# Placing the conditioning blocks inside the projections, the samples' tile at the head of the mix, and each expert pair finished before the next

## The chip, the cores and the metric

The kernel runs on one core of a Trainium2 chip. A core has a matrix engine (TensorE, PE in the profile), a vector engine (VectorE, DVE), an activation engine (ScalarE, ACT), GpSimd (POOL) and SyncE (SP), which here only issues DMAs. The engines run on their own and meet at semaphores. The metric is the device time of one launch in microseconds (us), the median of three timed runs.

## The reference, cut to what matters

One layer of a decoder on 512 prompt tokens and 8 x 4 sample tokens, width 1024, all in float32.

```
mod = silu(c) @ w_ada + b_ada                      # c: 1 + 8 rows, w_ada 1024 x 6144 (12 blocks of 512 columns)
sh1, sc1, gt1, sh2, sc2, gt2 = split(mod, 6)
h = rmsnorm(x, norm1_g) * (1 + sc1) + sh1
gate_b, gate_c, v_in, u = split(h @ w_in)          # four blocks of 512 columns
y_conv = gate_b * conv3(gate_c * v_in)
y_ssm  = S5(u): g = gelu(y); g * sigmoid(g @ w_glu + b_glu)
x = x + gt1 * (concat(rmsnorm(y_conv), rmsnorm(y_ssm)) @ w_out)
h = rmsnorm(x, norm2_g) * (1 + sc2) + sh2
# router: the best of 4 groups, then the best 2 of its 8 experts, weights w_k
x = x + gt2 * sum_k w_k * (silu(h @ w_gate[e_k]) * (h @ w_up[e_k])) @ w_down[e_k]     # 32 experts
y = rmsnorm(x, final_norm_g)
```

The last states of the convolution and of S5 are outputs too.

## The kernel before, in words

**One order by hand.** `bank_jobs` lists every use of the eight PSUM banks in the order in which PE fills them; PE opens job n once job n - 8 has been emptied by ACT ("a") or DVE ("v"). A name like `zc` (f, h) is one filling of a bank: `zu`, `zc`, `zv`, `zb` are the four blocks of the input projection, eight fillings each (four groups of 128 features, two halves of 272 tokens), `ada` c is block c of the conditioning product, `Y`/`YT` the S5 outputs and their transposes, `ss` sums of squares for the norms of the two halves, `gl` the gate's product, `mc`/`ms` (i, h) token tile i and column half h of the output projection over the convolution's and the state model's features, `m4` the 32 sample tokens' tile for all of that at once, `hT` the transposes of a tile of the second norm's output, `rl` its router logits.

**Weights.** SP streams w_ada, w_in, w_glu and w_out in blocks of 2 MB through three buffers of 16 KB a partition (`STREAM`, line 73). The block for a buffer is issued when PE has done the last job on the block that was there (`last_job_of`). Conditioning blocks 0 to 3 (needed for the first norm) come first, then the four of w_in, then conditioning blocks 4 to 9, w_glu, w_out. Blocks 10 and 11 are loaded apart (line 459) and multiplied within the mix, after the router products of tiles 3 and 4.

**A conditioning block** (`ada`, line 1403): 8 x 4 matmuls whose stationary operand has 9 columns (one for each row of c), the four quarters of the 512 columns into four partition groups of a bank. DVE adds the bias in four steps of 9 x 128 (`ada_rows`, line 948); the first four are turned by 16 transposes (line 1453). Blocks 4 to 9 go by DVE and GpSimd through a table in HBM, and back broadcast over the partitions (`gates`); ACT waits with emptying `Y` for those stores.

**The mix** (line 1588): tiles 0 to 3, then the samples' tile. Per tile: `mc` scaled by ACT, `ms` added by DVE, the gate and the residual (`x1_ready`), squares on ACT, the power on GpSimd, the second norm on DVE (`h2_ready`), transposes on PE, copies on ACT, router product on PE, bias on DVE. When the last tile's logits are in, DVE picks the experts.

**The experts.** 32 experts in 16 pairs, 3 MB each (two halves of gate/up of 1 MB, two of down of 512 KB), in five slots. SP loads expert 0 when `ada` 10 is done, 1 and 2 when `x1` is complete, 3 after the last `h2`, 4 after the last conditioning row has been stored; then expert k's gate/up when the gate/up product of pair (k - 5) // 2 is done and its down part when that pair's down product is done, all in one queue (`load_rest`, line 446). PE in turn c (line 1714): gate/up of pair c, transposes of the hidden rows of pair c - 1, transposes of the gathered tokens of pair c + 1, index product for c + 3, down product of pair c - 1. GpSimd gathers each pair's tokens by index and scatters its outputs.

**The tail.** The two expert rows of every token come back from HBM in five tiles (line 505). ACT scales the first by its weight (line 854), DVE adds the second, multiplies with the gate and adds `x1` (`add_up`), ACT squares, GpSimd takes the power; then ACT and GpSimd (lines 861 and 643) write the last norm of tiles 0 to 2 and DVE (line 1371) that of tiles 3 and 4.

## Time and profile before

| | us |
|---|---|
| median of 3 runs | 683.15 (681.45 to 684.49) |
| the profiled execution | 685.54 |
| its span in the trace | 683.2 |
| PE busy | 514.9 (75%) |
| DVE busy | 284.9 (42%) |
| ACT busy | 117.6 (17%) |
| GpSimd busy | 97.6 (14%) |
| moved by DMA | 168.21 MB |
| mean granted clock of TensorE | 0.884 of 2.4 GHz |

The span is cut by hand into stages in the prediction: input and conditioning (0 to 46), projections (46 to 187), conditioning again (187 to 214), S5 output and gate (214 to 256), mix (256 to 347), choice of experts (347 to 374), experts (374 to 643), tail. A busy share says how full an engine is in the mean; which engine sets a stage's length is read from the waits in it. A row of a timeline has the start in us, the duration in us, the engine, the line, the operation, what it writes and reads, how many instructions were merged, and in brackets the idle time ahead of it and what ended that. PE counts each float32 matmul as two records.

### The profile page before, as it was taken

The numbers are of one execution on the slowest core, as the hardware profiler recorded it, in microseconds if no ns is written. First come the engines' busy times: TensorE is split into PE (matmuls) and PEld (weight loads), VectorE is DVE, ScalarE is ACT, GpSimd is POOL, SyncE is SP. The second block draws the span as 40 slices with busy tenths as digits, with TensorE's granted clock in tenths as the row PEclk, the third lists the DMA queues.
The fourth block names the chain that finished last, engine by engine and source line by source line (L and its number), as shares of the span: only waits on it lengthen the run. The fifth ranks groups of instructions, "written<-read, shape, count | busy, mean of one in ns | idle before, by whom it ended". The sixth has DMA issues, their size and how long they took to land.

```text
span 683.2 us, 8768 instructions
## 1 busy us (share of the span) xinstructions
PE 514.9 (75%) x3444; PEld 310.8 (45%) x3444; DVE 284.9 (42%) x629; ACT 117.6 (17%) x205; POOL 97.6 (14%) x123
## 2 busy tenths in 40 slices
PE   0669999999947999998732997887878788867200
PEld 0558888888836885454431432332223232222000
DVE  6579748977223412444573131222121212110196
ACT  4511531000010421221211010001010100000151
POOL 4020020001000321100112011111010101100156
PEclk9879999999999889999965998999898989999755
DMA  8892342304099780010199869999999999994333
GB/s 290 375 269 111 125 45 27 124 4 127 0 381 417 245 312 0 1 61 32 39 406 369 343 267 418 414 415 409 410 399 413 383 411 386 418 403 163 147 156 131
DMA packets 31517, 168.21 MB, mean 246 GB/s; under 512 B 6475, under 2 KB 6683, under 8 KB 20123
## 3 DMA queue, kind: packets, MB, share of 16 engines
q1 hardware_dynamic: 24004, 149.94, 55.8%
q0 software_dynamic: 7472, 17.71, 8.5%
q8 instruction: 27, 0.44, 0.4%
q14 instruction: 14, 0.11, 0.0%
HBM read 161.13 MB, written 13.18 MB: 255 GB/s over the span
## 4 chain that ended last, share of the span: by engine, by line
PE 56%; DMA 24%; DVE 8%; SPq 4%; POOL 3%; issue 3%; ACT 2%; DVEq 0%; POOLq 0%; ACTq 0%
PE bank L1428 17%; DMA arena<-in_w_exp 17%; PE bank L1675 12%; PE bank L1566 7%; DMA arena<-in_w_ada 5%; PE bank L1704 5%; PE bank L1557 3%; PE bank L1412 2%; SPq L444 2%; DVE arena L894 2%; PE bank L1545 1%; PE bank L1658 1%; DMA arena<-h_rows,arena 1%; POOL arena L643 1%; DVE arena L903 1%
## 5 line engine op out<-in xcount | busy, mean ns | idle before, releaser
L1675 PE MATMUL bank<-arena 128*64 128x512 f32 x512 | 135.2, 688 | 49.7 <-DMA arena<-in_w_exp 47.7
L1428 PE MATMUL bank<-arena 128*128 128x272 f32 x512 | 119.6, 397 | 3.7 <-ACT arena L687 3.7
L1428 PEld LDWEIGHTS bank<-arena 128*128 128x128 f32 x512 | 98.3, 192 | 24.3 <-issue 3.8
L1675 PEld LDWEIGHTS bank<-arena 128*64 128x64 f32 x512 | 44.4, 157 | 139.0 <-issue 116.4
L894 DVE TENSOR_TENSOR arena<-arena 128x16 f32<-128x16 f32 (+11 forms) x196 | 94.5, 482 | 22.8 <-ACT arena L757 15.6
L1308 DVE COPY arena<-bank 128x256 f32<-128x256 f32 x16 | 6.8, 424 | 159.9 <-PE bank L1688 159.9
L1412 PE MATMUL bank<-arena 128*9 128x128 f32 x768 | 32.7, 346 | 35.5 <-DMA arena<-in_w_ada 31.5
L1704 PE MATMUL bank<-arena 128*64 128x512 f32 x256 | 58.2, 596 | 1.6 <-DVE arena L1308 1.6
L1566 PE MATMUL bank<-arena 128*128 128x512 f32 x128 | 58.0, 609 | 0.0
L623 POOL DMA_INDIRECT expert_rows<-arena x16 | 16.1, 1005 | 221.5 <-DVE arena L1316 188.9
L1412 PEld LDWEIGHTS bank<-arena 128*9 128x9 f32 x768 | 26.0, 114 | 41.1 <-issue 23.4
L1566 PEld LDWEIGHTS bank<-arena 128*128 128x128 f32 x128 | 24.4, 195 | 28.5 <-issue 28.1
L903 DVE SCALAR_TENSOR_TENSOR arena<-arena 128x16 f32<-128x16 f32 (+7 forms) x52 | 29.9, 575 | 17.4 <-POOL arena L522 11.1
L830 ACT ACTIVATE arena<-bank 128x256 f32<-128x256 f32 x16 | 6.2, 384 | 173.5 <-PE bank L1675 173.5
L814 ACT ACTIVATE arena<-bank 128x512 f32<-128x512 f32 x32 | 19.1, 597 | 78.8 <-PE bank L1704 53.1
L1704 PEld LDWEIGHTS bank<-arena 128*64 128x64 f32 x256 | 17.2, 137 | 29.8 <-issue 29.0
L1316 DVE COPY arena<-bank 128x512 f32<-128x512 f32 x16 | 11.1, 692 | 40.7 <-PE bank L1704 40.7
L967 DVE TENSOR_TENSOR arena<-bank,arena 9x128 f32<-9x128 f32 x48 | 13.6, 284 | 30.8 <-PE bank L1412 29.4
L1658 PE MATMUL bank<-arena 128*128 128x128 f32 x128 | 17.5, 282 | 7.7 <-DMA arena<-h_rows,arena 7.7
L613 POOL DMA_INDIRECT arena<-h_rows,arena x16 | 16.8, 1049 | 37.2 <-DVE arena L1284 24.0
L1658 PEld LDWEIGHTS bank<-arena 128*128 128x128 f32 x128 | 15.1, 146 | 8.6 <-issue 8.6
L1557 PE MATMUL bank<-arena 128*128 128x272 f32 x64 | 17.7, 444 | 0.0
(178 smaller groups left out, 468.7 us busy)
## 6 DMA issues: line engine op xcount, KB each, us to landing
arena<-in_w_exp SPq DMA_DIRECT2D x64, 1024.0 KB, 15.2
arena<-in_w_exp SPq DMA_DIRECT2D x64, 512.0 KB, 11.4
arena<-in_w_ada SPq DMA_DIRECT2D x12, 2048.0 KB, 12.3
arena<-in_w_in SPq DMA_DIRECT2D x4, 2048.0 KB, 13.1
arena<-in_w_out SPq DMA_DIRECT2D x2, 2048.0 KB, 9.8
arena<-expert_rows SPq DMA_DIRECT2D x4, 1024.0 KB, 7.9
arena<-in_x_prompt SPq DMA_DIRECT2D x4, 512.0 KB, 6.8
arena<-in_x_prompt POOLq DMA_DIRECT2D x4, 512.0 KB, 10.3
```

The source lines that it names most:

```text
L613: pool.indirect_dma_start(out=xg[c % 2], out_offset=None, in_=h2_d[:, :], in_offset=bass.IndirectOffsetOnAxis(ap=idx[:, c, 1:2], axis=0), ...
L623: pool.indirect_dma_start(out=y_d[:, :], in_=yo[c % 2], in_offset=None, out_offset=bass.IndirectOffsetOnAxis(ap=idx[:, c, 0:1], axis=0), b ...
L814: return nc.scalar.activation(out, src, ACT.Copy)
L894: link(V.tensor_tensor(out, a, b, op))
L903: link(V.scalar_tensor_tensor(out=out, in0=a, scalar=s, in1=b, op0=op0, op1=op1))
L1412: ins = mm(bk[32 * j:32 * j + ROWS, 0:QC], silT[:, k, :], w[:, k, QC * j:QC * (j + 1)], start=(k == 0), stop=(k == KT - 1))
L1428: ins = mm(bk[:, 0:HTOK], w[:, k, P * f:P * (f + 1)], hT[:, k, HTOK * h:HTOK * (h + 1)], start=(k == 0), stop=(k == KT - 1))
L1557: ins = mm(bk[:, 0:HTOK], w[:, k, P * m:P * (m + 1)], yT[:, k, HTOK * h:HTOK * (h + 1)], start=(k == 0), stop=(k == FT - 1))
L1566: ins = mm(bk[0:rows, :], src[:, k, t0:t0 + rows], wo[h][:, k0 + k, :], start=(k == 0), stop=(k == FT - 1))
L1658: ins = nc.tensor.transpose(banks[h // 4][:, P * (h % 4):P * (h % 4 + 1)], xg[c % 2][:, P * h:P * (h + 1)], ident)
L1675: ins = mm(out[CAP * e:CAP * (e + 1), :], x[:, 4 * h + kk, CAP * e:CAP * (e + 1)], slot[(2 * c + e) % NSLOT][h][:, kk, :], start=(h == 0 a ...
L1704: ins = mm(banks[6 + col][CAP * e:CAP * (e + 1), :], heT[c % 2][:, h, CAP * e:CAP * (e + 1)], slot[(2 * c + e) % NSLOT][2 + h][:, 512 * co ...
```

## The change

- **Conditioning blocks between the projections' runs.** `STREAM` becomes a table of (kind, block, buffer, job to wait for). Blocks 4 to 7 are multiplied after each of the four feature groups of `zc`, blocks 8 to 11 after each of those of `zv`; all eight pass through buffer 2, each issued when the one before is used up. ACT copies them raw, and DVE adds bias and gain once for all eight, between the convolution and `zb`.
- **A zero-padded stationary operand.** `silT` has 32 columns per k in place of 9, so that a block fills all 128 partitions; bias and gain rows are loaded broadcast to the quarters (16 DMAs of 512-byte pieces on SP, in place of 9 small ones). The first four blocks take one DVE step each for the bias, and four 128 x 128 transposes.
- **Squares summed early.** DVE adds the four groups of squared features (two steps), and PE's sums take 5 matmuls in place of 20, twice.
- **Samples' tile first.** `ORDER` is 4, 0, 1, 2, 3, and `OUT_SEQ` sets the mix's sequence.
- **Expert loads.** 0 and 1 are issued after the last `YT`, 2 and 3 when `x1` is complete, 4 after the last `h2`.
- **Pairs finished one by one.** In turn c PE does gate/up of c, tokens of c + 1, index product, hidden rows and down product of c. The turn after the last is gone.
- **Diagonal tail.** DVE builds ten 128 x 128 diagonal matrices of the weights; PE adds the two rows of each token as two matmuls over them, DVE multiplies with the gate out of PSUM and adds `x1`; all last norms are on DVE.

```
-STREAM = ([("ada", c) for c in range(4)] + [("in", c) for c in range(4)]
-          + [("ada", c) for c in range(4, 10)] + [("glu", 0), ("out", 0), ("out", 1)])
+STREAM = [("ada", 0, 0, None), ("ada", 1, 1, None), ("ada", 2, 2, None), ("ada", 3, 0, ("ada", 0)), ("in", 0, 1, ("ada", 1)),
+          ("ada", 4, 2, ("ada", 2)), ("in", 1, 0, ("ada", 3)), ("in", 2, 1, ("zu", (3, 1))), ("ada", 5, 2, ("ada", 4)),
+          ("ada", 6, 2, ("ada", 5)), ("ada", 7, 2, ("ada", 6)), ("in", 3, 0, ("zc", (3, 1))), ("ada", 8, 2, ("ada", 7)),
...
+                if kind == "ada" and c == 0:
+                    quarters(first_bias, t["b_ada"][:, 0:4 * 512], 4, row_in)
+                    quarters(g1_q, t["g1"], 2, row_in)
+                if kind == "ada" and c == 2:
+                    quarters(late_bias, t["b_ada"][:, 4 * 512:12 * 512], 8, late_row_in)
+                    quarters(g2_q, t["g2"], 2, late_row_in)
...
-            wait_full(sp, job("ada", 10))
-            load(0)
-            load_down(0)
+            for k in (0, 1):
+                load(k)
+                load_down(k)
             sp.wait_ge(x1_ready, 10)
-            for k in (1, 2):
+            for k in (2, 3):
...
-            for h in range(2):
-                act.wait_ge(mod_stored[h], 48)
...
+            def sum_squares(v):
+
+                tt(v[:, 0:2, :], v[:, 0:2, :], v[:, 2:4, :], ALU.add)
+                tt(v[:, 0, :], v[:, 0, :], v[:, 1, :], ALU.add)
+                dve.sem_inc(squares_summed, 1)
...
-                        ins = mm(bk[32 * j:32 * j + ROWS, 0:QC], silT[:, k, :], w[:, k, QC * j:QC * (j + 1)],
+                        ins = mm(bk[32 * j:32 * (j + 1), 0:QC], silT[:, k, :], w[:, k, QC * j:QC * (j + 1)],
...
-                for c in range(PAIRS + 1):
-                    if c < PAIRS:
-                        gate_up(p, c)
-                    if c >= 1:
-                        turn_he(p, c - 1)
+                for c in range(PAIRS):
+                    gate_up(p, c)
                     if c + 1 < PAIRS:
                         turn(p, c + 1)
                     if c + 3 < PAIRS:
                         find(p, c + 3)
-                    if c >= 1:
-                        down(p, c - 1)
+                    turn_he(p, c)
+                    down(p, c)
+
+            for i, (t0, rows) in enumerate(TILES):
+                pe.wait_ge(dg_ready, 2 * i + 2)
+                pe.wait_ge(y_in[i], 16)
...
+                for c in range(2):
+                    for h in range(2):
+                        out = banks[(2 * i + h) % 8][0:rows, :] if i < 4 else banks[0][rows * h:rows * (h + 1), :]
+                        ins = mm(out, dg[i][c][0:rows, 0:rows], y01[i][0:rows, c, 512 * h:512 * h + 512], start=(c == 0), stop=(c == 1))
```

On PE, from the S5 states to the S5 output, the program before has all conditioning blocks behind the projections (matmuls of 9 x 128 are a conditioning block, 32 to a block; 128x272 is a projection, 16 to a feature group):

```order
L1492 MATMUL bank<-arena 128x80 x32
L1503 MATMUL bank<-arena 64x80 x64
L1428 MATMUL bank<-arena 128x272 x192
L1412 MATMUL bank<-arena 9x128 x192
L1519 MATMUL bank<-arena 72x128 x8
```

and the changed one (L1400 is the projection, L1384 the conditioning block):

```order
L1466 MATMUL bank<-arena 128x80 x32
L1477 MATMUL bank<-arena 64x80 x64
L1400 MATMUL bank<-arena 128x272 x16
L1384 MATMUL bank<-arena 32x128 x32
...
L1400 MATMUL bank<-arena 128x272 x64
L1491 MATMUL bank<-arena 72x128 x8
```

The two middle rows stand there eight times in a row: eight blocks between the groups of `zc` and `zv`, none behind `zb`.

On PE at the end of the mix, the program before (L1566 the tiles' products, L1584 the samples' tile, L1600 transposes, L1615 router, L1412 conditioning, L1627 positions):

```order
L1566 MATMUL bank<-arena 128x512 x4
L1615 MATMUL bank<-arena 128x36 x8
L1584 MATMUL bank<-arena 32x512 x16
L1600 MATMUL bank<-arena 128x128 x8
L1615 MATMUL bank<-arena 128x36 x8
L1412 MATMUL bank<-arena 9x128 x32
L1600 MATMUL bank<-arena 128x32 x8
L1615 MATMUL bank<-arena 32x36 x8
L1412 MATMUL bank<-arena 9x128 x32
L1627 MATMUL bank<-arena 128x32 x20
```

and the changed one, from the second sum of squares (L1516) to the first router product, then its end (L1537 products, L1555 samples' tile, L1567 transposes, L1578 router, L1598 positions):

```order
L1516 MATMUL bank<-arena 32x1
L1555 MATMUL bank<-arena 32x512 x16
L1537 MATMUL bank<-arena 128x512 x12
L1567 MATMUL bank<-arena 128x32 x8
L1537 MATMUL bank<-arena 128x512 x4
L1578 MATMUL bank<-arena 32x36 x8
...
L1537 MATMUL bank<-arena 128x512 x12
L1567 MATMUL bank<-arena 128x128 x8
L1578 MATMUL bank<-arena 128x36 x8
L1567 MATMUL bank<-arena 128x128 x8
L1578 MATMUL bank<-arena 128x36 x8
L1598 MATMUL bank<-arena 128x32 x20
```

The samples' tile has moved from the end to the front, and the two conditioning blocks are gone.

On PE over the last pairs of experts, before (L1675 gate/up, L1688 hidden rows, L1658 tokens, L1704 down):

```order
L1675 MATMUL bank<-arena 64x512 x16
L1688 MATMUL bank<-arena 128x128 x2
L1704 MATMUL bank<-arena 64x512 x8
L1688 MATMUL bank<-arena 128x128 x2
L1696 REGISTER_ALU
L1704 MATMUL bank<-arena 64x512 x8
L1709 REGISTER_ALU
```

and after (L1646 gate/up, L1659 hidden rows, L1675 down, L1702 the diagonal products):

```order
L1646 MATMUL bank<-arena 64x512 x16
L1659 MATMUL bank<-arena 128x128 x2
L1667 REGISTER_ALU
L1675 MATMUL bank<-arena 64x512 x8
L1680 REGISTER_ALU
L1680 COMPARE_AND_BRANCH
L1702 MATMUL bank<-arena 128x512 x16
L1702 MATMUL bank<-arena 32x512 x4
```

One down product stands behind the last gate/up in place of two, and 20 matmuls follow the loop.

## Rows read from the trace of the kernel before

**Rows 1.** The page's slices of 17.08 us: granted clock and DMA share, in tenths

```profile
PEclk9879999999999889999965998999898989999755
DMA  8892342304099780010199869999999999994333
```

**Rows 2.** Timelines of DVE and PE, before the first projection

```profile
34.47 1.24 DVE L967 TENSOR_TENSOR arena<-bank,arena 9x128 f32<-9x128 f32 x4 [1.70 <-PE bank L1412]
...
46.03 4.27 PE L1428 MATMUL bank<-arena 128*128 128x272 f32 x10 [3.70 <-ACT arena L687]
```

**Rows 3.** PE's timeline, conditioning blocks 4 to 9

```profile
187.26 3.68 PE L1412 MATMUL bank<-arena 128*9 128x128 f32 x128
196.77 3.36 PE L1412 MATMUL bank<-arena 128*9 128x128 f32 x64 [5.83 <-DMA arena<-in_w_ada]
...
212.11 1.94 PE L1412 MATMUL bank<-arena 128*9 128x128 f32 x64 [1.72 <-DMA arena<-in_w_ada]
```

**Rows 4.** The loads of w_ada blocks; a piece of the chain; a costly group

```profile
DMA to landing us min/median/max: 7.5/12.3/22.1
99.14 88.21 PE bank L1428 x384
L1503 PE MATMUL bank<-arena 128*64 128x80 f32 x128 | 4.6, 233 | 0.7 <-ACT arena L728 0.7
```

**Rows 5.** Timelines of PE and ACT, from `YT` to the gate's products

```profile
232.47 6.14 PE L1545 MATMUL bank<-arena 128*128 128x1 f32 x40
238.55 17.67 PE L1557 MATMUL bank<-arena 128*128 128x272 f32 x64
238.31 0.66 ACT L752 ACTIVATE arena<-arena 128x544 f32<-128x544 f32 x1 [1.20 <-DVEq L1134]
```

**Rows 6.** Timelines of PE and DVE in the mix

```profile
256.06 10.46 PE L1566 MATMUL bank<-arena 128*128 128x512 f32 x24
266.36 3.97 PE L1545 MATMUL bank<-arena 128*128 128x1 f32 x40
321.94 3.60 PE L1566 MATMUL bank<-arena 128*128 128x512 f32 x8
327.17 3.64 PE L1584 MATMUL bank<-arena 128*32 128x512 f32 x32
325.57 0.75 DVE L1187 SCALAR_TENSOR_TENSOR arena<-bank,arena 128x512 f32<-128x512 f32 x1 [2.28 <-PE bank L1566]
347.03 0.18 DVE L1209 TENSOR_TENSOR arena<-bank,arena 32x36 f32<-32x36 f32 x1 [0.79 <-PE bank L1615]
```

**Rows 7.** Timelines of POOL, PE and SP, and one stretch's busy times

```profile
361.98 1.12 POOL L613 DMA_INDIRECT arena<-h_rows,arena  x1 [13.04 <-DVE arena L1284]
373.99 8.68 PE L1675 MATMUL bank<-arena 128*64 128x512 f32 x32 [1.17 <-DVE arena L1292]
414.15 9.08 PE L1675 MATMUL bank<-arena 128*64 128x512 f32 x32 [5.46 <-DMA arena<-in_w_exp]
619.49 8.78 PE L1675 MATMUL bank<-arena 128*64 128x512 f32 x32 [3.07 <-DMA arena<-in_w_exp]
396.89 0.80 SPq L444 DMA_DIRECT2D arena<-in_w_exp  x2
372.00:400.00 28.00, 26.00 (x138) 10.48 (x138) 7.51 (x20) 4.44 (x7) 3.67 (x4) 0.91 0.67 255
```

**Rows 8.** Timelines of PE, SP and DVE: the last down product and the tail

```profile
634.32 3.65 PE L1704 MATMUL bank<-arena 128*64 128x512 f32 x16 [1.13 <-DVE arena L1308]
643.12 2.46 SPq L505 DMA_DIRECT2D arena<-expert_rows  x5
655.59 1.23 DVE L1366 TENSOR_TENSOR arena<-arena 128x1024 f32<-128x1024 f32 x1
663.13 3.26 DVE L1366 TENSOR_TENSOR arena<-arena 128x1024 f32<-128x1024 f32 x1
676.89 1.27 DVE L1371 SCALAR_TENSOR_TENSOR arena<-arena 32x1024 f32<-32x1024 f32 x1 [0.70 <-POOL arena L522]
```

In the window row the columns are: the stretch, its length, busy us and instructions of PE, PEld, DVE, ACT and POOL, granted clock, DMA share, GB/s.

520 lines of the change are left out of this document (240 added, 280 removed).

## The prediction

> **What bounds the kernel now.** I read the slices first. DMA is busy nine tenths and more from 342 us to 615 (but for one slice of eight and one of six tenths) and little used from 51 to 188 and from 256 to 340 [rows 1]; in those two stretches PE works without a pause of note. So there are two programs: a front that PE bounds, and the experts, which the loading of 96 MB bounds. I then followed the waits stage by stage.
>
> The first projection starts at 46.03, after DVE's conditioning rows and ACT's scaling of h [rows 2]. PE is full until conditioning blocks 4 to 9: 187.26 to 214.05, in which six blocks take 26.8 us, where six times 1.94 would be 11.6; the rest is waiting for their loads and the half clock after the longer waits [rows 3]. The gate's products start at 238.55, as the last gelu (238.31) ends [rows 5]. The mix runs on PE from 256.06 to the last logits at 347.21 [rows 6]. The first gather is issued at 361.98, and gate/up of pair 0 runs 373.99 to 382.67. The DMA share of 372 to 400 is only 0.67: five slots are full, and expert 5's down part waits until 396.89, because pair 0's down product stands behind pair 1's gate/up. From pair 3 (414.15) to pair 15 (619.49) a pair takes 205.3 / 12 = 17.1 us, of which PE waits 3 to 5 for loads [rows 7]. The last down product ends at 637.97, the tail runs from 643.12 to 678.16, and 5 us of store and end follow [rows 8].
>
> **The change part by part.** Everything ahead of the experts counts in full: the 27 experts beyond the five slots can only be loaded once pair 0's gate/up is done, so the stream starts when the front ends.
>
> *(a) Input.* A conditioning block's bias is one DVE step in place of four that take 1.24 [rows 2]: some 1 us less ahead of blocks 1 to 3 and 0.9 behind the last, less 0.4 for a step that stays in each. Against it stand 16 small DMAs on SP (8 of them ahead of block 1) and 1 MB more to move. I take 1.5 us of gain, between 0 and 2.5; PE's transposes change from 16 small to four large ones, which costs nothing beside that.
>
> *(b) Projections.* The 26.8 us behind `zb` go. Eight blocks stand between `zc` and `zv` groups instead, 1.94 each at the full clock [rows 3]: 15.5. Each is issued as the one before is used up, and the shortest landing of such a load is 7.5 us, with nothing beside it. A feature group takes 88.21 / 384 x 32 = 7.35 [rows 4], so I expect a wait of about 0.3 with SP's step, seven times: 2.1. Block 8 is issued some 2 us behind a 2 MB w_in block and lands later: 2.5 more, and 1.0 for the clock that may fall. In sum 21.1, a gain of 5.7 (0 to 10). GpSimd's copies for T lie in the slices from 85 to 120 [rows 1], and block 5 is issued at about 107: if they overlap, it lands later, by some us at most. DVE's bias for all eight (two steps) and the convolution end well ahead of the last `zb`.
>
> *(b') 32 columns in place of 9.* Nothing in the trace loads 32. A matmul record with 9 columns takes 1.94 / 64 = 30 ns, one with 64 columns 4.6 / 128 = 36 ns [rows 3, 4]. The price is thus 0 to 0.4 us a block; I take 0, as 32 is nearer to 9. By the Trainium skill (TensorE: Matmul & The Clock Gate, LDWEIGHTS) a weight load takes columns / 1.2 ns, that is 26.7 in place of 7.5: an estimate of 1.2 us a block if nothing hid it, 15 for twelve. The row with 64 columns, load and matmul together 36 ns against the 53 of the rule, speaks against it.
>
> *(c) S5 output and gate.* The first squares take 6.14, but behind them PE waits for the last gelu anyway [rows 5]. What goes is the part of the first gate product that can now run early: 1.4 us (0 to 2.9). ACT no longer waits for the stores, which hid nothing on PE. The two DVE steps for the sum (2 us) lie under `Y`.
>
> *(d) Mix.* To the end of `ms31` PE took 256.06 to 325.54, 69.5. Out go 3.0 of the second squares (30 of 40 records at 0.1), tile 2's transposes (0.9) and a wait of 1.9; in come the samples' tile (3.64) and its transposes and router product (1.5); the products behind the squares ran some 2 us slow, which I count as gone: 67. The second squares now wait for gelu's chain plus two DVE steps, about 9.3 behind the last gate product, while PE has 10.3 of `mc` ahead of them. Behind `ms31` there were two chains in a row, 21.7 us, with a conditioning block in them [rows 6]. One is left: 2.2 for the last tile on DVE, then square, power, norm, transposes, copies and router. From `x1` to logits this takes 7.7 now for 32 tokens; with 128 I add 0.9: 10.8. In sum 91.2 becomes 77.7, a gain of 13.5 (8 to 18). What is late next is tile 3's own chain; the others have 10 us or more of products over them.
>
> *(e) First pair.* One conditioning row less on DVE: 0.85. The gather is issued at 361.98, while DMA is full of expert loads [rows 1]; after the change the loads are nearly through, since experts 0 and 1 are in long before and only 9 MB follow `x1`. From gather to gate/up 12.0 becomes about 8. Gain 4.8 (1 to 7).
>
> *(f) The stream.* From pair 0's end to the start of pair 15 it took 236.8 us [rows 7]. The idle third of 372 to 400 is 9 us. Now pair 0's down product follows its gate/up by 5.5 us, while SP still has 2 MB (5 us) in flight, so at most 1 or 2 us are idle. By 12 pairs at 17.1 the 26 1/3 experts need 225; I take 227, a gain of 10 (2 to 13). PE is not the bound: gate/up 8.8, tokens 1.0, index 0.3, hidden rows 0.4, about 1 for DVE's copy and down 3.6 make 15.1 of 17.1. The silu and product on ACT and DVE lie under the tokens' transposes.
>
> *(g) Last pair.* From gate/up's end (628.27) to the last down product's end 9.7 us pass; without pair 14's product it is 1 for silu, 0.4, 0.6 and 3.7 [rows 7, 8]: 5.7, a gain of 4 (2 to 5).
>
> *(h) Tail.* From issue to the last norm it takes 35.0 [rows 8]. After: first tile there after 4.9; four matmuls of 128x512 take 3.4 at the full clock (10.46 / 12 each [rows 6]) and some 2 more for tile 0, since PE comes out of idleness, as the 9.08 of a gate/up behind a wait shows. Then DVE: per tile two steps out of PSUM of 0.75 and one of 1.23, five times 2.8; 1.2 of waiting for PE; two norms of 1.3; 3.1 for the last square and power and 1.3 for the last norm: 22.3. In sum 32.7, a gain of 2.4 (-4 to 8). Here is the dearest unknown. A reason for more: DVE's sum took 3.26 in place of 1.23 while GpSimd multiplied [rows 8], and GpSimd multiplies no longer. The diagonals are built while the rows come in.
>
> **Sum.** 1.5 + 5.7 + 1.4 + 13.5 + 4.8 + 10 + 4 + 2.4 = 43.3 off the profiled span of 683.2: 639.9, or 642.2 by that execution's own 685.54. The median lies 2.4 below it; 683.15 - 43.3 = 639.9, so 640.
>
> **The rivals.**
> - *The stream keeps its pace and its hole* (12%). Slots, not order, set the pace: loads still wait for PE at the start, and (f) gives 2 in place of 10: 648. For it: DMA share above 0.9 all the way. Against it: the hole is at one place, in front of a wait for a down product.
> - *The tail's products at the half clock* (8%). Five tiles at 6.9 us with DVE idle between: PE ends 31 us after the first row is in, DVE needs 7 more, the tail takes 43: 650. For it: PE has nothing to do for 10 us before (637.97 to about 648). Against it: in the experts the clock is back within one gate/up.
> - *Blocks late in the projections* (5%). Landings like the median 12.3 and not 7.5 [rows 4]: seven waits of 5 us for the 5.6 counted, +29: 669. Against it: DMA is idle there [rows 1].
> - *Weight loads bound the blocks* (5%). Were 32 columns as dear as 64, 0.4 x 12 = 4.6 more: 645. The Trainium skill's rule above (TensorE: Matmul & The Clock Gate, LDWEIGHTS) would make it 655.
> - *Slower* (1%). Finishing each pair before the next leaves PE no work while hidden rows are made. If PE stays at 1.2 GHz through the loop, a pair takes twice 12.7 of matmuls (7.3 of gate/up, which is two down products of 3.65, and 5.4 of the rest) and 1 of waits, 26.4 in place of 17.1: 15 x 9.3 = 140 more, 780. It decides from a pair of 17.1 + 43.3 / 15 = 20 us. The granted clock of 0.91 in the loop's first stretch speaks against it.
> - *More than the sum* (9%): clock kept in the loop, (d) and (h) at their upper ends: 620 to 629.
>
> **How the numbers follow.** The forecast, all terms near my values, has 60%: 629 to 655 with the bounds above added as squares (about -9 and +14). That range takes in the first two rivals and the weight loads (25%). Left out are 5, 9 and 1%, some 15 to 20 in 100. Faster by over 0.5% (about what a measurement of this kernel can tell from no change) 98%, within it 1%, slower 1%.
>
> **What would show each step.** (a) First projection at 44 to 45. (b) `Y` at about 207, PE's idle time ahead of seven blocks under 0.5 and about 3 ahead of block 8; a block 1.9 us. (c) Last gate product at about 247. (d) Logits complete at about 325, transposes of tile 3 the only ones that wait over 2 us. (e) Gate/up of pair 0 at about 346. (f) DMA share above 0.9 from its end on, pair 15 at about 582. (g) 5.7 us to the last down product. (h) 33 us from the rows' load to the last norm, DVE full from the second tile on. I am wrong if DMA shows a hole in the loop after pair 1, if blocks wait over 3 us each, or if the tail's matmuls take 1.7 us each throughout.

## The result

The changed kernel takes 655.98 us (median of 4 runs, 654.28 to 665.56) beside 683.82 (681.45 to 685.48) for the kernel before in the same series: a ratio of 0.9587, 95% interval 0.9546 to 0.9628. That is 28 us faster. The forecast was 640, with a range of 629 to 655: the direction was right, the size was not, and the time lies 1 us above the range. The profiled execution took 654.28, with a span of 652.5 where the kernel before had 683.2. Ratios, here and below, are taken over the executions within 1.5% of the fastest of the same kernel, which leaves out the 665.56 here and, of e_front_split, the 660.98 that its trace is from.

The stages of the two traces, in us (in brackets the change that the prediction gave):

| stage | before | after | change |
|---|---|---|---|
| start to first projection (a) | 46.0 | 51.2 | +5.2 (-1.5) |
| to Y's start (b) | 167.9 | 164.4 | -3.5 (-5.7) |
| Y to first mix product (c) | 42.1 | 39.8 | -2.3 (-1.4) |
| mix to logits (d) | 91.1 | 81.0 | -10.1 (-13.5) |
| logits to gate/up of pair 0 (e) | 26.8 | 21.3 | -5.5 (-4.8) |
| gate/up of pair 0 itself | 8.7 | 9.7 | +1.0 |
| its end to pair 15's gate/up (f) | 236.8 | 229.2 | -7.6 (-10) |
| gate/up of pair 15 itself | 8.8 | 7.1 | -1.7 |
| to the last down product's end (g) | 9.7 | 5.9 | -3.8 (-4) |
| tail (h) | 35.0 | 33.0 | -2.0 (-2.4) |

These make 30.3 of the 30.7 us by which the spans differ.

### The profile page after: what moved, and what is told of

Its sections match the earlier page's. It is cut to its first block, busy times and chain, and to the rows that moved or that the text cites. A ratio compares the mean times of both kernels' runs of the same rounds, so it can differ in the third digit from the quotient of the medians.

```text
span 652.5 us, 8666 instructions
## 1 busy us (share of the span) xinstructions
PE 519.0 (80%) x3412; PEld 311.5 (48%) x3412; DVE 268.3 (41%) x603; ACT 111.7 (17%) x205; POOL 81.9 (13%) x117
## 4 chain that ended last, share of the span: by engine, by line
PE 49%; DMA 26%; SPq 11%; DVE 8%; issue 2%; POOL 1%; ACT 1%; DVEq 0%; POOLq 0%; ACTq 0%
DMA arena<-in_w_ada 11%; PE bank L1400 11%; DMA arena<-in_w_exp 10%; PE bank L1646 10%; PE bank L1537 7%; SPq L425 6%; SPq L417 5%; PE bank L1675 4%; PE bank L1384 3%; DMA arena<-in_w_in 3%; PE bank L1528 2%; PE bank L1702 2%; DVE arena L859 1%; PE bank L1629 1%; PE bank L1578 1%
## 5 line engine op out<-in xcount | busy, mean ns | idle before, releaser
L1646 PE MATMUL bank<-arena 128*64 128x512 f32 x512 | 126.2, 649 | 31.7 <-DMA arena<-in_w_exp 30.6
L1400 PE MATMUL bank<-arena 128*128 128x272 f32 x512 | 122.3, 400 | 3.9 <-DMA arena<-in_w_in 3.9
L1400 PEld LDWEIGHTS bank<-arena 128*128 128x128 f32 x512 | 98.0, 193 | 25.9 <-DMA arena<-in_w_in 4.2
L859 DVE TENSOR_TENSOR arena<-arena 128x16 f32<-128x16 f32 (+12 forms) x196 | 93.7, 478 | 23.6 <-ACT arena L728 13.7
L1646 PEld LDWEIGHTS bank<-arena 128*64 128x64 f32 x512 | 43.3, 149 | 113.3 <-issue 99.7
L1675 PE MATMUL bank<-arena 128*64 128x512 f32 x256 | 58.5, 597 | 11.8 <-DVE arena L1283 11.8
L1275 DVE TENSOR_TENSOR arena<-arena,bank 128x256 f32<-128x256 f32 x16 | 6.7, 422 | 142.6 <-ACT arena L814 142.6
L1537 PE MATMUL bank<-arena 128*128 128x512 f32 x128 | 56.7, 596 | 0.0
L1384 PE MATMUL bank<-arena 128*32 128x128 f32 x768 | 28.2, 310 | 34.0 <-DMA arena<-in_w_ada 31.5
L1384 PEld LDWEIGHTS bank<-arena 128*32 128x32 f32 x768 | 24.8, 126 | 37.9 <-issue 23.2
L1675 PEld LDWEIGHTS bank<-arena 128*64 128x64 f32 x256 | 19.6, 136 | 40.4 <-issue 37.9
L1537 PEld LDWEIGHTS bank<-arena 128*128 128x128 f32 x128 | 23.8, 190 | 27.8 <-issue 27.4
L1702 PE MATMUL bank<-arena 128*128 128x512 f32 (+1 forms) x40 | 18.7, 674 | 10.4 <-DMA arena<-expert_rows 10.4
L868 DVE SCALAR_TENSOR_TENSOR arena<-arena 128x16 f32<-128x16 f32 (+8 forms) x46 | 21.8, 474 | 10.5 <-POOL arena L490 9.1
L1629 PEld LDWEIGHTS bank<-arena 128*128 128x128 f32 x128 | 14.4, 146 | 15.3 <-issue 15.3
L1528 PE MATMUL bank<-arena 128*128 128x272 f32 x64 | 18.3, 444 | 2.2 <-ACT arena L723 2.2
L581 POOL DMA_INDIRECT arena<-h_rows,arena x16 | 16.8, 1050 | 21.1 <-DVE arena L1259 12.3
```

The source lines that it names most:

```text
L859: link(V.tensor_tensor(out, a, b, op))
L868: link(V.scalar_tensor_tensor(out=out, in0=a, scalar=s, in1=b, op0=op0, op1=op1))
L1384: ins = mm(bk[32 * j:32 * (j + 1), 0:QC], silT[:, k, :], w[:, k, QC * j:QC * (j + 1)], start=(k == 0), stop=(k == KT - 1))
L1400: ins = mm(bk[:, 0:HTOK], w[:, k, P * f:P * (f + 1)], hT[:, k, HTOK * h:HTOK * (h + 1)], start=(k == 0), stop=(k == KT - 1))
L1528: ins = mm(bk[:, 0:HTOK], w[:, k, P * m:P * (m + 1)], yT[:, k, HTOK * h:HTOK * (h + 1)], start=(k == 0), stop=(k == FT - 1))
L1537: ins = mm(bk[0:rows, :], src[:, k, t0:t0 + rows], wo[h][:, k0 + k, :], start=(k == 0), stop=(k == FT - 1))
```

## The profile after

The page's slices, each now 16.3 us (granted clock and DMA share in tenths, then GB/s), stand against [rows 1].

```profile
PEclk9977999999999979999955899999797979979786
DMA  8995037757598878010196499999999999994343
GB/s 293 331 303 224 1 131 74 256 200 303 177 248 30 224 288 341 0 41 32 38 383 258 161 396 414 414 416 417 417 416 416 419 412 416 415 416 201 119 181 137
```

The kernel before had

```profile
GB/s 290 375 269 111 125 45 27 124 4 127 0 381 417 245 312 0 1 61 32 39 406 369 343 267 418 414 415 409 410 399 413 383 411 386 418 403 163 147 156 131
```

The two slices of 343 and 267 GB/s behind the experts' start (376 to 410 us) are gone: from the slice at 392 us on the share is full at 412 to 419 GB/s. What is left of the hole lies ahead of that, 161 GB/s in the slice at 359 us and 396 in the next. In the granted clock, what is new is at the front, two slices of 7 tenths around the start of the first projection. Behind the mix there are two of 5 where there were one of 6 and one of 5. Slices of 7 tenths stand in the loop over the experts too, where before the lowest was 8; there the loads set the pace.

SyncE's and TensorE's timelines of the first 52 us (start, us, engine, line, what, count, and in brackets the idle time before it and who ended it), where before there was [rows 2]:

```profile
10.44 2.43 SPq L405 DMA_DIRECT2D arena<-in_w_ada  x2
12.91 6.93 SPq L398 DMA_DIRECT2D arena<-in_b_ada  x4
19.88 11.26 SPq L398 DMA_DIRECT2D arena<-in_g  x4
31.18 0.43 SPq L405 DMA_DIRECT2D arena<-in_w_ada  x1
...
42.27 3.55 PE L1384 MATMUL bank<-arena 128*32 128x128 f32 x64 [5.63 <-DMA arena<-in_w_ada]
46.63 0.66 PE L1427 MATMUL bank<-arena 128*128 128x128 f32 x4 [0.81 <-DVEq L921]
51.20 9.19 PE L1400 MATMUL bank<-arena 128*128 128x272 f32 x29 [3.92 <-DMA arena<-in_w_in]
```

Conditioning block 3 is issued at 31.18 behind 18 us of small loads, is waited for 5.6 us, and runs at the half clock (3.55 in place of 1.95). Where [rows 2] had ACT as the last to release the first projection, it is now the load of input block 0, by 0.2 us: ACT, where it is the last, ends the wait at 3.70.

TensorE's blocks between the feature pairs, for [rows 3], and the landing of w_ada's loads, for [rows 4]:

```profile
121.89 1.96 PE L1384 MATMUL bank<-arena 128*32 128x128 f32 x64
132.95 1.95 PE L1384 MATMUL bank<-arena 128*32 128x128 f32 x64 [1.57 <-DMA arena<-in_w_ada]
143.92 1.95 PE L1384 MATMUL bank<-arena 128*32 128x128 f32 x64 [1.49 <-DMA arena<-in_w_ada]
155.06 1.96 PE L1384 MATMUL bank<-arena 128*32 128x128 f32 x64 [1.65 <-DMA arena<-in_w_ada]
...
DMA to landing us min/median/max: 7.5/9.0/22.4
```

From the first squares to the gate, for [rows 5]:

```profile
234.06 1.15 PE L1516 MATMUL bank<-arena 128*128 128x1 f32 x10
235.13 0.73 PE L1528 MATMUL bank<-arena 128*128 128x272 f32 x2
236.88 1.27 PE L1528 MATMUL bank<-arena 128*128 128x272 f32 x2 [1.02 <-ACT arena L723]
238.74 1.27 PE L1528 MATMUL bank<-arena 128*128 128x272 f32 x2 [0.58 <-ACT arena L723]
240.58 15.02 PE L1528 MATMUL bank<-arena 128*128 128x272 f32 x58 [0.57 <-ACT arena L723]
```

The granted clock (third column from the end) over the gate's first products, before and then after:

```profile
238.50:240.50 2.00, 2.00 (x7) 1.54 (x6) 1.70 (x5) 1.75 (x2) 1.92 (x4) 0.50 1.00 426
242.50:244.50 2.00, 2.00 (x7) 1.50 (x6) 0.00 (x0) 0.49 (x1) 0.37 (x1) 0.59 1.03 434
```

```profile
240.50:242.50 2.00, 1.92 (x4) 1.51 (x5) 1.82 (x4) 1.80 (x3) 2.00 (x4) 0.50 0.95 385
242.50:244.50 2.00, 2.00 (x8) 1.55 (x7) 0.00 (x0) 0.00 (x0) 2.00 (x5) 0.73 1.05 436
```

The end of the mix and pair 0, for [rows 6, 7]: tile 2's router, tile 3's transposes and router, then the turn and gate/up of pair 0.

```profile
324.53 1.95 PE L1578 MATMUL bank<-arena 128*128 128x36 f32 x16 [0.84 <-ACT arena L754]
329.88 1.97 PE L1567 MATMUL bank<-arena 128*128 128x128 f32 x8 [3.40 <-DVE arena L1165]
332.58 3.60 PE L1578 MATMUL bank<-arena 128*128 128x36 f32 x16 [0.73 <-ACT arena L754]
...
354.67 1.94 PE L1629 MATMUL bank<-arena 128*128 128x128 f32 x8 [3.03 <-DMA arena<-h_rows,arena]
357.69 9.72 PE L1646 MATMUL bank<-arena 128*64 128x512 f32 x32 [1.07 <-DVE arena L1267]
```

The same router product takes 1.95 us for tile 2 and 3.60 for tile 3. And the end, for [rows 8]:

```profile
605.93 3.65 PE L1675 MATMUL bank<-arena 128*64 128x512 f32 x16 [0.81 <-DVE arena L1283]
619.96 18.74 PE L1702 MATMUL bank<-arena 128*128 128x512 f32 x40 [10.37 <-DMA arena<-expert_rows]
```

## The experiments

All start from the changed kernel, whose ratio to the kernel before is 0.959; ratios below are to the kernel before too, with 95% intervals. A warning on the totals: in seven traces, the changed kernel's among them, the head's loads are as in the changed kernel, and their first projections start at 51.2, 51.7, 52.3, 53.0, 53.7, 54.4 and 54.8 us. The profiled execution of the changed kernel is the earliest of them, so stages, not totals, are compared where a few us matter. Each kernel has one trace, and a stage has a spread of its own among kernels that do not differ in it. From the first projection to Y it is 164.4 us in the changed kernel and 161.5 to 170.0 in the eleven others that keep the blocks between the projections; from Y to the first mix product 39.8 to 41.3 (twelve traces with the squares summed early). From the mix to the last router product it is 80.7 to 80.8 wherever the mix is not touched, and in the stream 228.3 to 229.7, so there a us means something.

### The head: who makes conditioning block 3 late?

**e_front_late.** The late bias and gain rows are loaded behind input block 2.

```
-                if kind == "ada" and c == 2:
+                if kind == "in" and c == 2:
                     quarters(late_bias, ...)
                     quarters(g2_q, ...)
```

> The changed kernel, with its second set of eight broadcast loads (late_bias and g2 in quarters) issued behind the load of input block 2 instead of between the loads of conditioning blocks 2 and 3. Nothing is left out. Theory A (SyncE's queue: these eight issues hold SyncE for some 11 us of the 8.6 us by which conditioning block 3 is issued later than before): ada 3 is issued at about 24 us instead of 31.2, its matmuls start near 36 instead of 42.3, the first projection near 45 to 46 instead of 51.2, and the whole is 5 to 6 us shorter (about 650). Rival B (the first set of eight, or the 32 columns of each conditioning block, make the input late): the first projection stays at 50 to 51 and the time within 1 us of 656.

651.85 us, ratio 0.953 (0.947 to 0.958). Block 3 starts at 38.07 and the first projection at 46.07, as theory A had it, though in this trace 4.6 of the 5.1 us are given back before Y (215.14): blocks 6 and 8 wait 2.0 and 3.6 us and take 3.2 and 3.4 in place of 1.95. That is not shown to be a price of this order: in e_front_split below, which loads the late rows early again, the same two blocks wait 2.2 and 3.4 us.

**e_front_whole.** The host lays the rows out in 128 partitions; four loads in place of sixteen.

```
-                    quarters(first_bias, t["b_ada"][:, 0:4 * 512], 4, row_in)
-                    quarters(g1_q, t["g1"], 2, row_in)
+                    sp.dma_start(first_bias, t["bq"][:, 0:4, :]).then_inc(row_in, 16)
+                    sp.dma_start(g1_q, t["g1q"]).then_inc(row_in, 16)
...                  # late_bias and g2_q in the same way
```

> The changed kernel, with the bias and gain rows laid out by the host in 128 partitions, so that four loads of one DMA each, at the same places, take the place of the sixteen broadcast quarters. The bytes written to the arena are the same, and nothing is left out. Theory A1 (what holds SyncE is the form of the sixteen loads, many small pieces out of one row each): the four issues take under 1 us each, ada 3 is issued near 23, and the first projection starts at 45 to 46, the time about 650. Rival A2 (the bytes themselves fill the queue ahead of block 3): 1 MB more at some 230 GB/s is 4 to 5 us, the first projection starts at 49 to 51 all the same. Rival B (the 32 columns of a conditioning block): also no earlier than 50.

651.69 us, ratio 0.951 (0.946 to 0.956). Block 3 at 37.56, first projection 45.73, Y 211.45 (4.2 sooner than in the changed kernel). The bytes, then, are not what is late. But two theories still fit: that the broadcasts hold SyncE, or that they hold the DMA engines.

**e_front_split.** As e_front_whole, but sixteen loads of 32 partitions each.

```
-                    sp.dma_start(first_bias, t["bq"][:, 0:4, :]).then_inc(row_in, 16)
+                    for j in range(4):
+                        sp.dma_start(first_bias[32 * j:32 * (j + 1), :, :], t["bq"][32 * j:32 * (j + 1), 0:4, :]).then_inc(row_in, 16)
...                  # the other three in the same way
```

> As e_front_whole (rows laid out by the host for 128 partitions), but still sixteen loads of 32 partitions each, at the places of the sixteen broadcast quarters; the same bytes, and each partition's row in one piece instead of 2 to 8 pieces of 512 bytes. Nothing is left out. Theory K (the number of pieces holds SyncE, 32 x 8, 32 x 2 for each load): the sixteen issues take 0.4 to 0.9 us each, ada 3 is issued near 22 to 24 and the first projection starts at 43 to 46. Rival L (it is the number of issues, sixteen instead of four, that fills the queue): SyncE is held for 8 to 11 us again by the last four, and the first projection starts at 50 or later.

Each theory was half right, in a way that parts the two causes. SyncE is free: the last eight issues take 3.6 us in all, and block 3 is issued at 23.81, 7 us sooner than in the changed kernel. It is waited for 5.71 us all the same, starts at 42.13, and the first projection at 51.10. Ratio 0.958 (0.950 to 0.966), an interval that tells no gain from one of 5 us; the stages show that there is none at the head. So SyncE's 18 us of issuing are not the cause, and theory A falls.

```profile
13.36 1.81 SPq L397 DMA_DIRECT2D arena<-in_g2q  x4
23.81 0.35 SPq L404 DMA_DIRECT2D arena<-in_w_ada  x1
...
42.13 3.60 PE L1383 MATMUL bank<-arena 128*32 128x128 f32 x64 [5.71 <-DMA arena<-in_w_ada]
```

What differs is the speed of the DMA engines. Of the stretch 17 to 22 us: length, busy us (instructions) of PE, PEld, DVE, ACT and POOL, granted clock, DMA share, GB/s; first the changed kernel, then e_front_split, then e_front_whole:

```profile
17.00:22.00 5.00, 1.65 (x32) 1.68 (x36) 0.00 (x0) 4.58 (x6) 0.36 (x1) 1.00 1.13 280
```

```profile
17.00:22.00 5.00, 1.88 (x36) 1.91 (x40) 0.00 (x0) 4.75 (x7) 0.19 (x1) 1.00 1.04 282
```

```profile
17.00:22.00 5.00, 3.12 (x64) 3.06 (x64) 0.00 (x0) 4.50 (x6) 0.43 (x1) 1.00 1.03 425
```

The share is full in all three, the rate is not. From 29 to 33 us the same: 227, 240 and 421. The trace of e_front_split is that of its longest execution, but its granted clock in the two stretches is the changed kernel's (1.00 in both, and 0.86 beside 0.87). That it is the 32 partitions and not the broadcast source, which the changed kernel has besides, rests on this one trace. That the rate is low with such loads does not: in the six other kernels that load as the changed one does, the two stretches move 236 to 336 and 193 to 232 GB/s, and e_front_late, with only the first set of rows in its old place, moves 247 in the first stretch and 438 in the second.

**e_front_cols.** Sixteen loads of the same bytes again, but each over all 128 partitions and a quarter of the columns.

```
-                        sp.dma_start(first_bias[32 * j:32 * (j + 1), :, :], ...)
+                        sp.dma_start(d[:, w * j:w * (j + 1)], v[:, w * j:w * (j + 1)]).then_inc(done, 16)   # d, v: all columns in a row, w a quarter
```

> As e_front_split (sixteen loads, the same bytes from the rows laid out by the host), but each load takes a quarter of the columns of all 128 partitions, in pieces of 256 to 1024 bytes, instead of all columns of 32 partitions. Nothing is left out. e_front_split showed SyncE free (issues of 0.43 to 0.5 us each) and ada 3 late all the same, with 282 GB/s from 17 to 22 us and 240 from 29 to 33, where e_front_whole moved 425 and 421. Theory M (a load over 32 partitions keeps only part of the DMA engines' throughput, whatever its pieces): here the two stretches move 400 GB/s or more, ada 3 starts at 37 to 39 and the first projection at 43 to 46.5. Rival N (small pieces or sixteen loads do it): the stretches stay at 220 to 300 GB/s, ada 3 at 41 to 43 and the first projection at 50 to 52.

Theory M: 402 and 384 GB/s in the two stretches (the second a little under the 400 that it said), block 3 at 37.36, the first projection at 45.06; 649.47 us, ratio 0.951 (0.947 to 0.955). SyncE is held here (5.16 us for the last four issues) and it does no harm. Neither sixteen loads nor pieces of 256 bytes matter; loads over 32 partitions do.

```profile
18.43 5.16 SPq L399 DMA_DIRECT2D arena<-in_g2q  x4
...
17.00:22.00 5.00, 2.73 (x52) 2.77 (x56) 0.00 (x0) 4.35 (x6) 0.58 (x1) 1.00 1.11 402
```

The Trainium skill has this (SBUF — State Buffer, Door 1: The DMA port swizzle): a load's rate depends on how many of the 16 ports its partitions reach, and 32 partitions in a row reach eight. By that rule such a load moves at half of the full rate; the traces go that way, with 227 and 280 GB/s in the changed kernel's two stretches, where such loads run among others, against 421 and 425 in e_front_whole.

### The blocks between the projections

**e_blocks_behind.** All eight late blocks behind `zb`, over three buffers.

```
-                    if c in (1, 2):
-                        ada(4 * c + f)
...
             project(3, "zb")
+            for c in range(4, 12):
+                ada(c)
```

> The changed kernel with all eight late conditioning blocks behind the four projections, over three buffers, instead of one behind each feature pair of zc and zv. Nothing is left out. Theory I (a block behind the projections costs its transfer, one behind a feature pair its 1.95 us and what is left of a load of 7.5 to 9 us over 7.6 us of projection): the six blocks of the kernel before took 26.7 us behind zb, two more at some 5 us each make 36 to 38, against 8 x 1.95 and waits of 5.5, 21 us, so from the first projection to Y's start 179 to 182 instead of 164.4, and about 15 us more in all, 670 to 673. Rival J (their transfers run beside the projections wherever they stand): 4 to 6 us more, 660 to 662.

671.99 us, ratio 0.987 (0.984 to 0.991). From the first projection (53.68) to Y (232.51) 178.8 us in place of 164.4: theory I. Placing the blocks is worth 14.4 us against the changed kernel's trace, 9 to 17 against the others that keep them there. Six of the eight waited for their loads, and behind the longer waits they ran at the half clock:

```profile
196.15 3.70 PE L1384 MATMUL bank<-arena 128*32 128x128 f32 x128
204.93 3.64 PE L1384 MATMUL bank<-arena 128*32 128x128 f32 x64 [5.09 <-DMA arena<-in_w_ada]
209.83 3.62 PE L1384 MATMUL bank<-arena 128*32 128x128 f32 x64 [1.25 <-DMA arena<-in_w_ada]
214.72 1.95 PE L1384 MATMUL bank<-arena 128*32 128x128 f32 x64 [1.27 <-DMA arena<-in_w_ada]
```

**e_in3_late.** Input block 3 is loaded behind conditioning block 9 and not ahead of block 8 (one entry of `STREAM` moved by two places).

> The changed kernel with the load of input block 3 issued behind that of conditioning block 9 instead of ahead of that of block 8. Nothing is left out. Theory E (the waits of some 1.5 us before blocks 6, 7 and 8 are lengths of single loads, 7.5 to 9 us against the 9.5 us of a projected feature pair, and only one of the loads, 22.4 us, shares the queue with input block 3): block 8 is waited for less (0 to 0.5), block 9 or 10 more (3 to 6), and the first projection's start to Y's start stays at 164 to 167. Rival F (the order costs the whole 4.7 us of these waits): 160 to 161.

657.62 us, ratio 0.965 (0.961 to 0.970). From 52.95 to 220.33, 167.4 us: just above theory E, and inside the spread of the kernels that load in the old order (164.4 to 170.0 without e_best), so the 3 us over the changed kernel are not shown to come from the order. Rival F's 160 to 161 did not come. The wait that was to come before block 9 or 10 is spread over three: block 8 no longer waits (0.17), but block 6 waits 2.6 us here and runs at 3.13, and blocks 10 and 11 wait 1.3 and 1.6 in place of 0.3 and 0.2. This order of the loads gains nothing.

### The mix and the squares

**e_squares_undone.** Both sums of squares as twenty products on TensorE.

```
-                    ins = mm(bk[0:rows, i:i + 1], src[:, 0, t0:t0 + rows], one, start=True, stop=True)
+                    for k in range(FT):
+                        ins = mm(bk[0:rows, i:i + 1], src[:, k, t0:t0 + rows], one, start=(k == 0), stop=(k == FT - 1))
```

> The changed kernel with the squares summed on TensorE in twenty products as before, and the sums on VectorE left out. Nothing of the result is left out. Theory: the first twenty take some 6 us at half the granted clock behind YT, and the gate follows at half clock as before, so from Y's start to the mix 42 instead of 39.8; the second twenty stand in the mix at 3 us instead of 0.6; in all 4 to 5 us more, about 660. Rival (the clock comes back earlier because TensorE has the twenty products to do): within 1 us of 656.

662.48 us, ratio 0.968 (0.964 to 0.973). From Y to the mix 42.0 us, 2.2 more than in the changed kernel and 0.7 more than in the slowest trace with the edit; from there to the end of the last router product 84.6 against 80.7, 3.9 more. The edit is worth 4.6 to 6.1 us, where this kernel's expectation had 4 to 5 and the prediction's (c) and (d) 6.4 (1.4 in the gate, 3.0 of squares and 2 of slow products in the mix).

### The experts

**e_pairs_undone.** The loop's old order on all four engines; here TensorE's part.

```
-                for c in range(PAIRS):
-                    gate_up(p, c)
+                for c in range(PAIRS + 1):
+                    if c < PAIRS:
+                        gate_up(p, c)
+                    if c >= 1:
+                        turn_he(p, c - 1)
                     ...                  # turn(c + 1), find(c + 3)
-                    turn_he(p, c)
-                    down(p, c)
+                    if c >= 1:
+                        down(p, c - 1)
```

> The changed kernel with the loop over pairs in its old order on all engines: a pair's transposes of he, and its down product, one turn later, in 17 turns. Nothing is left out. Theory: this edit carries nearly all of the gain of the stream and of the last pair, (229.2 + 5.9) against (236.8 + 9.7), so this kernel gives back 9 to 11 us, with 236 to 237 from the end of gate/up of pair 0 to the start of that of pair 15, and 9 to 10 behind it: about 666. Rival: the stream was shortened by the earlier loads of experts 0 and 1 and by the three slots' order, and then this kernel keeps 229 to 231 in the stream and gives back only the 3.8 of the last pair: about 660.

669.81 us, ratio 0.979 (0.972 to 0.985). The stream takes 235.9 us again and the end 9.7: the theory. The loop's order alone carries 6.7 + 3.8 of the gain, and the slots' order and the earlier loads at most 0.9. The rate of the loads says where it went, from the end of pair 0's gate/up to the start of pair 15's; first the kernel before, then the changed one:

```profile
DMA packets 19381, 92.27 MB, mean 390 GB/s; under 512 B 3796, under 2 KB 3796, under 8 KB 12459
```

```profile
DMA packets 19543, 92.59 MB, mean 404 GB/s; under 512 B 3877, under 2 KB 3877, under 8 KB 12626
```

92.3 MB at 390 GB/s are 236.8 us, 92.6 at 404 are 229.2. What is left of the hole in the changed kernel (columns as in the stretches above):

```profile
367.00:374.00 7.00, 6.30 (x42) 3.07 (x42) 2.71 (x9) 1.54 (x3) 0.00 (x0) 1.00 0.78 296
374.00:380.00 6.00, 6.00 (x30) 2.25 (x26) 0.87 (x2) 0.04 (x1) 2.05 (x2) 1.00 0.89 296
380.00:400.00 20.00, 18.48 (x112) 8.46 (x112) 6.34 (x20) 3.16 (x6) 2.03 (x2) 1.00 1.02 415
```

**e_loads_late.** Experts 0 and 1 loaded with 2 and 3.

```
-            for k in (0, 1):
-                load(k)
-                load_down(k)
             sp.wait_ge(x1_ready, 10)
-            for k in (2, 3):
+            for k in (0, 1, 2, 3):
```

> The changed kernel with experts 0 and 1 loaded with 2 and 3, behind the last step of the mix, instead of 85 us earlier. Nothing is left out. Theory G (the gather of pair 0 is late in the kernel before because five experts' loads stand ahead of it in the DMA engines): here 12.6 MB stand ahead of it instead of 6.3, at some 370 GB/s 17 us more, of which some 12 are hidden by the routing; from the end of the logits to gate/up of pair 0 26 to 30 us instead of 21.3, and 4 to 7 us more in all, 660 to 663. Rival H (the 5.5 us came from the conditioning blocks that no longer stand in the mix, and the loads don't matter): 21 to 23 us.

664.12 us, ratio 0.974 (0.970 to 0.978). From the gather's issue to the first turn 8.35 us (354.19 to 362.54) against 4.2, and 25.6 from the last router product to gate/up in place of 21.5: theory G, a little under its lower bound of 26. The early loads of two experts are worth 4.1 us there. The last down product ends 9.5 us later in this trace than in the changed kernel's, and the rest of that is no price of this edit: the head is 1.1 later, the stages from there to the mix, which come ahead of the moved loads or wait for none of them, are 2.7 longer, gate/up of pair 15 and the last down product ran partly at the half clock here and not in the changed kernel's trace (8.8 and 5.4 in place of 7.1 and 3.7), and 1.8 come back in pair 0 and the stream.

### The granted clock and the tail

**e_tail_old.** The old tail in place of the diagonal products.

```
-                for c in range(2):
-                    for h in range(2):
-                        ... mm(out, dg[i][c][0:rows, 0:rows], y01[i][0:rows, c, 512 * h:512 * h + 512], ...)
+                nc.scalar.activation(acc[i][0:n, :], y01[i][0:n, 0, :], ACT.Copy, scale=wk[0:n, i, 0:1])
+                stt(a_, y01[i][0:rows, 1, :], wk[0:rows, i, 1:2], a_, ALU.mult, ALU.add)
...              # norms of tiles 0 to 2 on ACT and GpSimd again
```

> The changed kernel with the tail of the kernel before (ScalarE scales the first choice, VectorE adds the second and multiplies by the gate, ScalarE and GpSimd share the first three norms) in place of the diagonal products on TensorE. Nothing is left out. Theory: from the last scatter's end the tail takes 35 us instead of 33, and the time is 2 us longer, about 658. Rival (the diagonal products cost more at half the granted clock than they save, tile 0 alone took 6.7 us): the tail takes 31 to 33 here and the time is the same or shorter.

661.34 us, ratio 0.965 (0.958 to 0.973). From DVE's first step behind the last scatter (620.90) to the end of the last norm (656.18) 35.3 us; in the changed kernel 33.3 (614.48 to 647.78). The theory holds: 2 us. The rest of the 5.4 us between the medians is not the tail's: the first projection alone starts 3.6 us later in this trace.

**e_warm_all.** The rows as in e_front_whole, and products that nobody reads where TensorE would stand still. In the mix ahead of tile 3's transposes (the other two places alike, into bank 2, four and nine):

```
+                if i == 3:
+                    for _ in range(4):
+                        mm(bank(open_job.next)[:, :], ident, fg[:, 0:512], start=True, stop=True)
                 pe.wait_ge(h2_ready, p + 1)
```

> The changed kernel with the bias and gain rows laid out by the host (as in e_front_whole), and with products of the identity that nobody reads put where TensorE would stand still: four ahead of the transposes of tile 3 (mix), four ahead of the first turn of the stream, nine ahead of the diagonal products. Nothing is left out. Theory C (it is the granted clock that makes the last tile's router, gate/up of pair 0 and tile 0 of the tail twice as long): tile 3's router takes 1.9 us instead of 3.6 and its transposes 1.05 instead of 1.97, so from the last mix product to the end of the logits 11 instead of 13.4; gate/up of pair 0 takes 7.1 to 8.5 instead of 9.7; the diagonal products take 15.5 instead of 18.7, the tail 30.5 instead of 33; in all 5 to 7 us less than the kernel with the rows laid out alone (651.7), about 646. Rival D (the clock isn't kept by such products, or what is late there is VectorE and the transfers): the three stages keep their lengths within 0.5 us, and the time stays at 651 to 652.

644.50 us, ratio 0.945 (0.942 to 0.948), 7.2 us under e_front_whole by the medians and 4.3 by the ratios, whose intervals overlap a little. TensorE's timeline at the three places, the unread products being L1566, L1690 and L1702:

```profile
322.64 3.68 PE L1566 MATMUL bank<-arena 128*128 128x512 f32 x8
326.22 1.09 PE L1572 MATMUL bank<-arena 128*128 128x128 f32 x8
328.15 1.95 PE L1583 MATMUL bank<-arena 128*128 128x36 f32 x16 [0.84 <-ACT arena L754]
...
345.50 5.50 PE L1690 MATMUL bank<-arena 128*128 128x512 f32 x8
350.83 1.04 PE L1634 MATMUL bank<-arena 128*128 128x128 f32 x8
352.94 7.09 PE L1651 MATMUL bank<-arena 128*64 128x512 f32 x32 [1.08 <-DVE arena L1267]
...
602.98 7.99 PE L1702 MATMUL bank<-arena 128*128 128x512 f32 x18
613.28 15.81 PE L1711 MATMUL bank<-arena 128*128 128x512 f32 x40 [2.31 <-DMA arena<-expert_rows]
```

Tile 3's transposes take 1.09 and not 1.97, its router 1.95 and not 3.60, gate/up of pair 0 7.09 and not 9.72, the diagonal products 15.81 and not 18.74; from the last mix product to the last router product's end 11.0 and not 13.4; the tail 30.2 and not 33.3. That is theory C, and the three places together shorten by 8.1 us (2.4, 2.6 and 3.1). The four ahead of the first turn overran the gather: the turn starts 6.45 us behind the gather's issue in place of 4.2, and gate/up 1.3 us later by the same measure, which is to be taken off.

**e_best.** With four unread products more, ahead of the first projection, and three ahead of the first turn.

```
+            for _ in range(4):
+                mm(bank(open_job.next)[:, :], ident, mod_first.rearrange("p c n -> p (c n)"), start=True, stop=True)
             project(0, "zu")
```

> The kernel with the rows laid out by the host and with the unread products (e_warm_all), with four such products more ahead of the first projection, and three instead of four ahead of the first turn of the stream. Nothing is left out. Theory C: the first 32 products of the projection that ran at half the granted clock (31.2 to 32.2 us for the run instead of 29.6) are 1 to 2 us shorter; the first turn comes 0 to 1 us sooner; 643 us. Rival D: no further change, 644.5, since the wait ahead of the first projection ends by the load of input block 0 and the products only delay it.

640.89 us (637.71 to 642.68), ratio 0.941 (0.938 to 0.943): the fastest, 1.9% under the changed kernel by the ratios of the two. The first projection's run takes 29.60 us from 42.93 on, all at the full clock, in place of 32.2 in e_warm_all.

```profile
38.88 3.60 PE L1432 MATMUL bank<-arena 128*128 128x512 f32 x8
42.93 29.60 PE L1400 MATMUL bank<-arena 128*128 128x272 f32 x128 [0.45 <-DMA arena<-in_w_in]
```

## Why the prediction came out as it did

By the traces 43.3 us were promised and 30.7 came. (The squares give -9 and +14 around 640, which is 631 to 654; the range of 629 to 655 was a little wider than its working, and the time lies outside both.) The miss of 12.6, step by step:

- **(a) Input, 6.7 us of the miss and the step that failed.** The prediction priced the sixteen small loads as issues on SP and 1 MB of bytes, and gave the head a gain of 1.5 with a bound of no loss. They cost 5 us and more, as loads over 32 partitions keep the DMA engines at 193 to 336 GB/s while they run, so that conditioning block 3 is there 5 us later (e_front_split, e_front_cols). The bound excluded a loss without a row for it. DVE's saving came: from block 3's end to the first projection it is 5.4 us where it was 7.4. With full-width loads the first projection starts at 42.9 to 45.7 (four kernels), around the promised 44.5, and the two of them that change nothing else take 649.5 and 651.7 us, inside the range.
- **(b) Projections, 2.2.** The mechanism was right (e_blocks_behind: 14.4 us, of which 178.8 - 167.9 = 10.9 stand for the two blocks that came from the mix). The eight blocks and their waits cost 21.1 us, as said: 15.6 of products and 5.5 of waits, where the sum had 5.6. But the single waits stand elsewhere: not seven of 0.3 and 3.5 more at block 8, but 1.57, 1.49 and 1.65 ahead of blocks 6, 7 and 8 and 0.2 to 0.3 behind, and in other traces at other blocks; with them the kernels' sums of waits are 5.0 to 8.0. What the sum left out is what lies between the products. From the first `zc` product to Y it is 110.8 us (104.80 to 215.61) where the same projections took 88.2 (99.07 to 187.26): 22.6 more, so 1.5 us go at the sixteen changes between projection and block. The other 0.6 is the first projection's run (31.88 us after 31.31), which starts at the lower clock. **(b')** was right: 1.95 us a block with 32 columns, 1.94 with 9. The 1.2 us a block that the prediction worked out from the Trainium skill's rule (TensorE: Matmul & The Clock Gate, LDWEIGHTS) for weight loads that nothing hides are not there.
- **(c) Gate, 0.9 better.** Six of the 64 records of gate products run ahead of the wait for the last gelu, as predicted. What was not counted is that their old place was at the half clock: granted 0.50 at 238.5 before, and 0.59 as late as 242.5 to 244.5. The other 58 still start at it (0.50, then 0.73) but leave it sooner: 15.02 / 58 = 0.259 each, before 17.67 / 64 = 0.276 [rows 5]. That puts the gain at 2.3 here; the stage's 39.8 us are the shortest of twelve traces (to 41.3), and in the middle of them the gain is 1.7, near the 1.4. The prediction also read [rows 5] a little wrong: the last gelu starts at 238.31 and ends at 238.97, 0.4 us after the gate's first product has started.
- **(d) Mix, 3.4 short.** To the end of `ms31` 67.4 us, as said (67). Behind it 13.6 in place of 10.8: the chain of the last tile was taken from a trace in which that tile had 32 tokens and TensorE had just worked. Now TensorE waits 3.4 us for DVE, and the transposes and the router run at the half clock (granted 0.50 from 330 us on), 2.4 us more by e_warm_all.
- **(e) First pair, 0.7 better, and 1.0 lost in gate/up itself**, which starts at the half clock (granted 0.50 until 362 us). e_loads_late shows that the loads of experts 0 and 1 carry 4.1 us of it, as argued.
- **(f) Stream, 2.4 short.** The mechanism is shown by e_pairs_undone. The hole did not close wholly: expert 5's down part still waits for pair 0's down product, and between 367 and 380 us DMA moves 296 GB/s in place of 415 (rows above, under e_pairs_undone). That is 13 x (1 - 296 / 415) = 3.7 us where the prediction had 1 to 2.
- **(g), (h)** as predicted, within 0.4 us. The 2 us of tile 0 at the half clock were real: 3 us by e_warm_all. Gate/up of pair 15, in none of the terms, is 1.7 us shorter: it ran at the full clock in this trace (7.1; the others have 7.1 to 9.9).

Of the rivals, none is what happened. The half clock in the tail did not last beyond tile 0 (granted 1.00 from 627 us on), and the stream did not keep its hole. The head's loss was on nobody's list.

What stays open: why the head of the same program varies by 3.6 us from kernel to kernel, and why gate/up of a pair sometimes takes 7.1 and sometimes 9 to 10 us in the loop, where DMA bounds it. For pair 15 nothing hides it: from the start of its gate/up to the last down product's end it is 13.0 us in the changed kernel and 17.5 in e_front_whole.

## What to carry to other kernels

Load small tables over all 128 partitions, laid out on the host, above all when a large load that somebody waits for stands behind them: the price is paid by that load and not by the small ones. Four loads or sixteen made no difference of note (first projection at 45.7 and 45.1), and the issuing engine's long issue times do not tell whether it matters. When an edit shortens what another engine does, look at where TensorE will then stand still ahead of work that the end depends on, and price that work at the half clock, or give TensorE unread products to do. Waits on loads that arrive just in time wander from block to block and from trace to trace: forecast their sum, and do not read a cause into a single one of them, nor into a stage whose spread you do not know.
